# The order of a top-k expert choice: last tile first, ranked bank by bank, decode rows placed between later steps

### Which function is being tuned?

```python
q = (xb @ w_q).reshape(blk, PEER_HEADS, 2, PEER_KDIM // 2)        # 8 heads, 2 halves, 128 wide
s = jnp.einsum('thcd,hcnd->thcn', q, sub_keys)                     # 128 keys
s1, i1 = lax.top_k(s[:, :, 0], 16)
s2, i2 = lax.top_k(s[:, :, 1], 16)
cand = (s1[..., :, None] + s2[..., None, :]).reshape(blk, 8, 256)
sc, ci = lax.top_k(cand, 16)
e1 = jnp.take_along_axis(i1, ci // 16, axis=-1)
e2 = jnp.take_along_axis(i2, ci % 16, axis=-1)
eidx = e1 * 128 + e2
g = jax.nn.softmax(sc, axis=-1)
act = jax.nn.gelu(jnp.einsum('td,thkd->thk', xb, u_tab[eidx]))
coef = (g * act)
return jnp.einsum('thk,thkd->td', coef, v_tab[eidx])
```

### What does the change do?

The last tile is chosen first. Its score products come between its query products, one bank of four score rows after every second pair of heads, and VectorE ranks each bank when it is copied. The decode rows are chosen after it. TensorE computes the queries of the first tile before it shifts the decode choice, and turns the third tile's indices (`turn(0)`) right behind the queries, ahead of the decode row sums. VectorE's eight row dots and the row weights move into the third tile's ranking, as steps beside it, and its addition of the row sums moves into the first tile's ranking.

```diff
@@ GpSimd
-            pool.wait_ge(chosen, l * (TILES + 2) + 2)
+            pool.wait_ge(chosen, l * (TILES + 2) + 3)
@@ TensorE
             def last_queries():
+                copied = []
                 for h in range(PH):
...
                     m.then_inc(act_bank_full, 1)
+                    copied.append(na[0])
+                    if h % 2 and h > 1:
+                        scores(0, copied[h - 2], (h // 2 - 1,))
+                scores(0, copied[PH - 1], (PH // 2 - 1,))
...
             last_queries()
-            got = na[0]
-            pe.wait_ge(act_bank_free, got)
...
             m.then_inc(act_bank_full, 1)
-            scores(0, got)
-
-            pe.wait_ge(chosen, l * (TILES + 2) + 1)
+            q0 = queries(0)
+            pe.wait_ge(chosen, l * (TILES + 2) + 2)
...
             m.then_inc(dve_bank_full, 1)
-            q0 = queries(0)
...
             pe.sem_inc(queried, 1)
+            turn(0)
 
             pe.wait_ge(dec_coefs_ready, l + 1)
...
-            ahead(2)
-            turn(0)
-            ahead(1)
+            ahead(3)
@@ ScalarE
+                    if h % 2 and h > 1:
+                        first_scores(h // 2 - 1)
+                first_scores(PH // 2 - 1)
+                act.sem_inc(scores_ready, 1)
+
+            def first_scores(g):
+                b = take()
+                act.copy(sc[:, 4 * g:4 * g + 4, :], b[:, :].rearrange("p (a c) -> p a c", a=4)).then_inc(act_bank_free, 1)
+                act.wait_ge(act_bank_free, na[0])
+                act.sem_inc(first_scores_ready, 1)
...
-            scores(0)
-            exps(0, DP, 1)
+            exps(0, P, PH)
+            exps(1, DP, 1)
             queries(1)
...
             scores(1)
-            exps(1, P, PH)
             act.wait_ge(dots_ready, l * (GT + 1) + 1)
...
-            ahead(2)
             turn(0)
-            ahead(1)
+            ahead(3)
@@ VectorE
-            top16(2 * nh, lambda i: sc[0:r, i, :], lambda i: v16[0:r, i, :], lambda i: i16[0:r, i, :])
+            for part in range(parts[0] if parts else 1):
+                first = part * 4
+                if parts:
+                    parts[1](part)
+                top16(4 if parts else 2 * nh, lambda i: sc[0:r, first + i, :], lambda i: v16[0:r, first + i, :],
+                      lambda i: i16[0:r, first + i, :])
...
+            tile(0)
+            keep(1)
+            dve.sem_inc(chosen, 1)
+
             step.clear()
...
             choose(DP, 1, scd, lambda: None)
...
-            tile(1)
-            keep(1)
+            def row_dot(k):
+                def work():
+                    if k == 0:
+                        dve.wait_ge(dec_rows_spread, l + 1)
+                    dve.wait_ge(rows_landed[k], 16 * (l * (GROUPS // 2) + 1))
+                    step(dve.tensor_tensor_reduce(ring[k], ring[k], xrep, 1.0, 0.0, ALU.mult, ALU.add, ddot[:, k:k + 1]))
+                    dve.sem_inc(rows_free, 1)
+                    if k == DK - 1:
+                        dve.sem_inc(dots_ready, 1)
+                return work
...
+            tile(2, [later] * 4 + [row_dot(k) for k in range(DK)] + [later, row_weights])
             dve.sem_inc(chosen, 1)
 
-            dve.wait_ge(dec_rows_spread, l + 1)
-            for k in range(DK):
-                dve.wait_ge(rows_landed[k], 16 * (l * (GROUPS // 2) + 1))
-                step(dve.tensor_tensor_reduce(ring[k], ring[k], xrep, 1.0, 0.0, ALU.mult, ALU.add, ddot[:, k:k + 1]))
...
-            tile(2)
-            dve.sem_inc(chosen, 1)
...
-            tile(3, [group(n, n == 0) for n in range(half)])
+            groups = [group(n, n == 0) for n in range(half)]
+            tile(3, groups[:2] + [add_rows] + groups[2:])
```

More of the change, by code:

```diff
@@ L453, in program @@
     scores_ready = sem("scores_ready")
+    first_scores_ready = sem("first_scores_ready")
     scores_used = sem("scores_used")
@@ L912, in last_queries, with scores @@
                     m.then_inc(act_bank_full, 1)
-            def scores(slot, got):
+                    copied.append(na[0])
+                    if h % 2 and h > 1:
+                        scores(0, copied[h - 2], (h // 2 - 1,))
+                scores(0, copied[PH - 1], (PH // 2 - 1,))
+            def scores(slot, got, groups=range(HC // 4)):
                 pe.wait_ge(act_bank_free, got)
-                for g in range(HC // 4):
+                for g in groups:
                     b = abank()
@@ L1275, in last_queries @@
                     act.copy(pqd[:, :, h, h * DEC:(h + 1) * DEC], b[:, :, P:P + DEC]).then_inc(act_bank_free, 1)
+                    if h % 2 and h > 1:
[7 more added lines that the diff above has]
+                act.sem_inc(first_scores_ready, 1)
             def scores(turns):
-                if turns:
-                    act.wait_ge(scores_used, l * TILES + turns)
+                act.wait_ge(scores_used, l * TILES + turns)
                 for g in range(HC // 4):
@@ L1680, in _, with choose @@
         add_out()
-        def choose(r, nh, sc, wait_places, beside=()):
+        def choose(r, nh, sc, wait_places, beside=(), parts=None):
             beside = list(beside)
@@ L1824, in peer, with tile, keep @@
             norm(())
+            def tile(turns, beside=()):
+                step.clear()
+                if turns:
+                    dve.wait_ge(scores_ready, l * (TILES + 1) + turns + 1)
+                choose(P, PH, sc, lambda: dve.wait_ge(indices_turned, 1 + l * DT + (turns > 2) + (turns > 3)), beside,
+                       None if turns else (HC // 4, lambda g: dve.wait_ge(first_scores_ready, l * HC // 4 + g + 1)))
+                dve.wait_ge(top_exps_ready, l * (TILES + 1) + turns + 1)
+                gates(P, PH, coef.rearrange("p (h k) -> p h k", h=PH))
+            def keep(t):
+                step(dve.tensor_copy(gt[:, t, :], coef))
+                step(dve.tensor_copy(eix[:, t, :], e2f[:, 0, :]))
+            tile(0)
+            keep(1)
+            dve.sem_inc(chosen, 1)
             step.clear()
-            dve.wait_ge(scores_ready, l * (TILES + 1) + 1)
+            dve.wait_ge(scores_ready, l * (TILES + 1) + 2)
             choose(DP, 1, scd, lambda: None)
-            dve.wait_ge(top_exps_ready, l * (TILES + 1) + 1)
+            dve.wait_ge(top_exps_ready, l * (TILES + 1) + 2)
             gates(DP, 1, e2f[0:DP, 1, 0:TOPK].unsqueeze(1))
@@ L1836, in peer @@
             dve.sem_inc(chosen, 1)
[L1838 to L1848, removed]
@@ L1850, in peer @@
-            tile(1)
-            keep(1)
-            dve.sem_inc(chosen, 1)
-            dve.wait_ge(dec_rows_spread, l + 1)
-            for k in range(DK):
-                dve.wait_ge(rows_landed[k], 16 * (l * (GROUPS // 2) + 1))
-                step(dve.tensor_tensor_reduce(ring[k], ring[k], xrep, 1.0, 0.0, ALU.mult, ALU.add, ddot[:, k:k + 1]))
-                dve.sem_inc(rows_free, 1)
-            dve.sem_inc(dots_ready, 1)
-            dve.wait_ge(act_results, HEADS + l * (GT + 1) + 1)
@@ L1871, in peer @@
-            dve.wait_ge(dve_bank_free, nv[0])
+            def row_dot(k):
[8 more added lines that the diff above has]
+                return work
@@ new lines, in row_weights, with later @@
+            def row_weights():
+                dve.wait_ge(act_results, HEADS + l * (GT + 1) + 1)
+                step(dve.tensor_tensor(dcf, ddot, dex[:, DK:2 * DK], ALU.mult))
+                step(dve.tensor_tensor(dw, small[:, 32:32 + DEC].unsqueeze(1).broadcast_to([P, DK, DEC]),
+                                       dcf.unsqueeze(2).broadcast_to([P, DK, DEC]), ALU.mult))
+                dve.sem_inc(dec_coefs_ready, 1)
+            def later():
+                pass
+            tile(2, [later] * 4 + [row_dot(k) for k in range(DK)] + [later, row_weights])
@@ L1873, in group, with add_rows @@
+            dve.sem_inc(chosen, 1)
+            def add_rows():
+                for c in range(2):
+                    b = take()
+                    x = xs[0:DEC, TILES, c * 512:(c + 1) * 512]
+                    dve.tensor_tensor(x, x, b[0:DEC, :], ALU.add).then_inc(dve_bank_free, 1)
+                dve.wait_ge(dve_bank_free, nv[0])
             def group(n, wait):
```

### Where does the old version spend its time?

How to read it: one execution, slowest core, us unless ns; L and a number is a source line. 1 busy time by engine, 2 the same in 40 slices (tenths; PEclk the granted TensorE clock), 3 DMA queues, 4 the chain that set the end, 5 groups by cost and what they waited for, 6 DMA issues and landing times.

```text
span 3514.2 us, 56871 instructions
## 1 busy us (share of the span) xinstructions
PE 3166.5 (90%) x17422; PEld 2035.5 (58%) x17422; DVE 2641.7 (75%) x5828; ACT 402.2 (11%) x954; POOL 1628.0 (46%) x1447
## 2 busy tenths in 40 slices
PE   6989898999867899999999899899677999999997
PEld 3452224697733566666656685797533666666654
DVE  5997772196999888888777231487999888888777
ACT  1112112111200000000000100111100100000000
POOL 3756650010047655677666000010077666666664
PEclk9999998999989999999999999999888999999999
DMA  5878986033379999999999327324299999999998
GB/s 202 303 267 313 326 283 188 29 109 115 99 267 401 390 410 410 404 410 410 409 410 410 115 79 64 140 69 143 85 380 397 409 410 410 396 410 410 409 410 333
DMA packets 299980, 1021.62 MB, mean 291 GB/s; under 512 B 57805, under 2 KB 59253, under 8 KB 296638
## 3 DMA queue, kind: packets, MB, share of 16 engines
q0 software_dynamic: 188928, 687.95, 51.0%
q1 hardware_dynamic: 84928, 324.07, 24.1%
q10 hardware_dynamic: 25982, 7.72, 2.4%
HBM read 1013.90 MB, written 5.72 MB: 290 GB/s over the span
## 4 chain that ended last, share of the span: by engine, by line
PE 48%; DMA 19%; DVE 15%; issue 13%; POOL 3%; DVEq 1%; ACT 1%; POOLq 0%; SPq 0%; ACTq 0%; PEldq 0%
PE ps L735 7%; DMA hn<-peer_v_in,area 7%; PE ps L1026 7%; PE ps L1017 6%; PE ps L747 6%; PE ps L898 5%; DMA hn<-peer_u_in,area 5%; PE ps L816 4%; PE ps L949 3%; DMA area<-peer_v_in,area 3%; DMA area<-peer_u_in,area 2%; DVE area L1925 2%; PE ps L937 2%; POOL area L641 2%; PE ps L910 2%
## 5 line engine op out<-in xcount | busy, mean ns | idle before, releaser
L641 POOL DMA_INDIRECT area<-peer_u_in,area x396 | 488.7, 1234 | 901.6 <-DVE area L1925 414.9
L1026 PE MATMUL ps<-area 128*128 128x512 f32 x1600 | 741.4, 606 | 35.3 <-DVE area L1913 35.1
L1017 PE MATMUL ps<-hT,area 128*128 128x256 f32 x3200 | 723.3, 379 | 0.0
L1017 PEld LDWEIGHTS ps<-hT,area 128*128 128x128 f32 x3200 | 608.0, 190 | 168.0 <-issue 95.7
L641 POOL DMA_INDIRECT area<-peer_v_in,area x396 | 458.5, 1158 | 363.1 <-DVE xs L1930 150.9
L1026 PEld LDWEIGHTS ps<-area 128*128 128x128 f32 x1600 | 294.1, 192 | 340.2 <-issue 338.3
L1925 DVE CUSTOM_DVE_ANT_0 area<-area,hn 128x1024 f32<-128x1024 f32 x384 | 455.1, 1224 | 27.4 <-DMA area<-peer_u_in,area 21.6
L937 PE MATMUL ps<-area 128*128 128x32 bf16 x6144 | 192.5, 177 | 115.2 <-DVE area L1816 113.0
L937 PEld LDWEIGHTS ps<-area 128*128 128x128 bf16 x6144 | 186.3, 97 | 188.0 <-issue 162.6
L1930 DVE SCALAR_TENSOR_TENSOR hn<-area,hn 128x1024 f32<-128x1024 f32 x192 | 246.0, 1281 | 46.0 <-DMA area<-peer_v_in,area 42.5
L1930 DVE SCALAR_TENSOR_TENSOR xs<-area,xs 128x1024 f32<-128x1024 f32 x192 | 246.3, 1283 | 41.5 <-DMA area<-peer_v_in,area 27.5
(11 more groups left out here) (269 smaller groups left out, 3630.9 us busy)
## 6 DMA issues: line engine op xcount, KB each, us to landing
area<-peer_v_in SPq DMA_DIRECT2D x256, 512.0 KB, 6.7
area<-peer_ut_in SPq DMA_DIRECT2D x200, 512.0 KB, 8.7
area<-wq_in SPq DMA_DIRECT2D x8, 2048.0 KB, 18.7
hn<-peer_ut_in SPq DMA_DIRECT2D x28, 512.0 KB, 3.6
gain<-peer_ut_in SPq DMA_DIRECT2D x28, 512.0 KB, 3.6
area<-w_in_c_in SPq DMA_DIRECT2D x6, 2048.0 KB, 7.5
area<-w_in_a_in SPq DMA_DIRECT2D x5, 2048.0 KB, 11.6
area<-peer_u_in,area POOLq DMA_INDIRECT x396
```

Source lines behind the costliest of these rows:

```text
L641: pool.indirect_dma_start(ring[r], None, ins[what + str(l)], bass.IndirectOffsetOnAxis(ap=idx[:, i:i + 1], axis=0)).then_inc(rows_landed[r ...
L1017: m = pe.matmul(ps[c % 2][:, 0:DT * P], us[c][:, k, :], hT[:, k, 0:DT * P], start=(k == 0), stop=(k == KD - 1))
L1026: m = pe.matmul(ps[2 + 2 * t + h][:, :], cT[:, c % 2, t * P:(t + 1) * P], vs[c % 2][:, h * 512:(h + 1) * 512], start=False, stop=False, sk ...
```

### How fast was the old version?

| what | value |
| --- | --- |
| median of 3 runs | 3507.42 us (3500.57 to 3509.78) |
| the profiled execution's own time | 3516.04 us |
| its span in the trace | 3514.2 us |
| TensorE busy | 3166.5 us (90%) |
| VectorE busy | 2641.7 us (75%) |
| ScalarE busy | 402.2 us (11%) |
| GpSimd busy | 1628.0 us (46%) |
| chain that ended last | TensorE 48%, DMA 19%, VectorE 15%, issue 13% |

### What was expected?

The stage was taken as bound by TensorE first, VectorE after it. Bank waits of 5 to 6 us and perhaps 2 us of clock put gate products 7 us later per layer, 14 us in two: 3521 us, range 3503 to 3537.

### What happened to the run time?

Slower: a run takes 0.97% more time than it did.

The changed kernel takes 3542.62 us (median of 4 runs, 3539.26 to 3546.37) against 3508.6 us for the kernel before (now 4 runs, 3500.57 to 3511.76): a ratio of 1.0097, with a 95% interval of 1.0079 to 1.0115. It is slower by 34.0 us. The profiled execution took 3542.41 us, its span 3540.6 us.

What follows compares the result with a forecast made beforehand.

Steps and rivals of the forecast that it cites:

- The direction: Whole kernel: slower, chance 0.57, against 0.33 for within 0.3% and 0.10 for faster.
- both places of idle time: TensorE, layer 0's stage: 7 to 8 us waiting for the decode choice, then 5 to 6 us lost with four banks full.
- the gate products 7 us later in each layer: End of the choosing stage on TensorE: gate products start 7 us later per layer, 14 us in two.
- The term for the decode choice: TensorE's wait for the decode choice, ending near 744 us: 7 to 8 us, replacing the old 6.63 us idle time.
- The step that failed first: VectorE's last-tile ranking by banks: only a fourth, near 5 us, stays behind the last scores at about 705 us.
- The second step: TensorE's idle time for the decode choice, 6.63 us before, only moves: it waits 7 to 8 us after the next queries.
- The wait for banks: TensorE fills its four query banks by about 781 us and loses 5 to 6 us, perhaps 2 more of clock.
- VectorE would be early at the following tile and then wait: VectorE reaches the tile after the row dots some 20 us earlier, but its groups wait for TensorE.
- the dots sit on ScalarE's path: Row dots, inside the next tile, end near 787 us instead of 770; ScalarE empties the following query banks only after them.

### Why was the prediction right in kind and too small in size?

The main cause: up to the gate products of each layer's choosing stage TensorE is the engine that sets the pace, and the change makes it stand idle twice, for 18.33 us in all instead of 6.63 us. It waits 10.97 us for the decode choice, which now follows a whole tile's ranking on VectorE (6.63 us before), and 7.36 us for a PSUM bank, which ScalarE does not copy because it waits for the eight row dots that now sit inside a ranking. With both waits taken out (ScalarE copies the banks before it waits for the dots, TensorE takes the decode choice one query bank later) and all else of the change left in, the kernel took 3496.85 us against 3542.62 us. So the two waits, with the low clock behind them, cost the changed kernel 45.8 us. This includes the wait that the kernel before already had; that kernel took 3510.01 us beside these runs. What the earlier ranking is worth by itself, no run shows.

- The direction, and both places of idle time, were forecast and found. The prediction said 3521 us, with 3503 to 3537 as its range; 3542.62 us lies above it. It forecast the gate products 7 us later in each layer; they came 14.3 us later in layer 0 and 15.7 us later in layer 1.
- The 7 us were made up of next to nothing for the decode choice, 5 to 6 us for the banks and perhaps 2 us of clock. In layer 0 the decode choice took 5.8 us more than before (4.34 us more of waiting, 1.49 us more of slow products) and the banks 9.4 us, while the other parts became 1.1 us shorter. The term for the decode choice is the main error.
- The step that failed first stands behind that term: ranked by banks, "only a fourth of it, near 5 us, stays behind the last scores". The third bank of score products is issued only behind the last two heads' queries, directly before the fourth (16 products in one run at 694.58 us), so two banks stay behind: from 696.40 to 706.13 us, 9.7 us. The code shows why: each bank's score products are sent one pair of heads later than its queries, except the last bank's, which follow at once. The last scores came about 2 us sooner than assumed, so the ranking ended 2.7 us later than forecast, counted from the first query product. The wait was forecast at 7 to 8 us and took 10.97 us.
- The second step is "the old idle time moves and does not vanish". It put the longer wait and the clock behind it at next to no cost. The spread of the decode rows and the first tile's scores, which now stand behind the wait, took 9.74 us instead of 5.59 us, and this delays the first tile's ranking and with it the dots. Against that the first tile's queries, which had stood behind the old wait, took 28.86 us instead of 31.52 us.
- The wait for banks was sized nearly right: forecast 5 to 6 us and 2 us of clock, measured 7.36 us and 2.06 us (44.94 us against 42.88 us for the 384 query products).
- That VectorE would be early at the following tile and then wait was right, though it was 12.4 us early and not 20 us, counted from the first query product. It then waited 11.2 us for the turned indices (5.95 us before), so nothing of its lead reached the gate products.
- That the dots sit on ScalarE's path was right, and it is the part that does the most alone. The dots moved beside the first tile's ranking, as the only change to the kernel before, cost 31.9 us, nearly the whole loss.
- The loss does not divide into shares. ScalarE's copies moved ahead of its wait for the dots alone gave back 18.9 us, the later wait for the decode choice alone 14.7 us, both 45.8 us: behind the first wait TensorE reaches the second later, so either hides part of the other. With the first wait gone, the second grew from 7.36 to 14.39 us.

The Trainium skill, Perfetto Trace Analysis, section "Matmuls", asks that independent groups of products rotate through PSUM banks, so that one bank is emptied while the next is filled. The traces here add to it: with four banks in rotation TensorE stood idle for 7.36 us when the emptying engine had stopped for 33.21 us at an instruction that had nothing to do with them.

### What carries over to other kernels?

An engine that empties PSUM works in its written order: before a result is made later, look at what stands behind the wait for it on the engine that takes it. If work is moved into idle time of an engine that does not set the pace, follow every semaphore it raises to the engine that does; here VectorE's wait for the decode rows' sums fell from 14.21 to 5.7 us in layer 0, while TensorE's two waits came to 18.33 us against one of 6.63 us. Take two waits in series out together before judging what either costs.

### What did the runs show of the hardware?

The forecast had no clock cost behind the wait for the decode choice. Behind this wait of 10.97 us TensorE ran at a mean granted clock of 0.56 for the next 11 us although it was busy all the time, and 4 spread and 32 score products took 9.74 us. In the kernel without the two waits the same products took 5.59 us (734.68 to 740.27 us), with a granted clock of 1.00. The Trainium skill, TensorE: Matmul & The Clock Gate, section "HAM oscillation — how this bites in real kernels", says that a wait can send the array back to half rate, so that the next batch begins slow; this trace agrees, with 0.56 in that stretch. The cost behind a wait did not grow in proportion to the wait: behind 14.39 us of waiting the next 128 products took 16.79 us up to the following scores, behind 7.36 us 16.19 us, and without a wait a third of 43.04 us, 14.35 us.
